# A hybrid decoder layer on one core: prompts' output projection beside the last value pages, samples' projection apart

## The chip, the core and the metric

The kernel runs on one core of a Trainium2 chip. The engines are TensorE (PE), VectorE (DVE), ScalarE (ACT), GpSimd (POOL) and SyncE (SP); each works off its own instructions in order, and they wait for each other through semaphores. SP issues nearly all transfers from HBM; sixteen DMA engines carry them out. The metric is the device time of one execution in microseconds (us).

## The reference, cut to what matters

One layer for a prompt of 512 tokens and 8 sample sequences with one new token each, which have 4096 past tokens in a cache of 128-row pages (32 pages a sequence, 512 KB each for keys and for values). The model width is 2048.

```python
def hybrid_layer(x, prev_pool, prev_conv, prev_ffn, attn_fn, ...):
    xn = rms_norm(x, norm1_g)
    proj = xn @ w_in                                   # 2048 x 5640
    u_pool, h_b, h_c, h_x, q, k, v, f_logit = jnp.split(proj, [...], axis=-1)
    y_pool, pool_state = causal_pool_mix(u_pool, prev_pool, pool_w, pool_scale)    # 512 columns
    conv_out, conv_state = causal_dwconv(h_c * h_x, prev_conv, conv_w)
    y_conv = h_b * conv_out                                                        # 512 columns
    ...
    y_att = attn_fn(q, k, v, logf)                     # 8 heads of 128; samples attend to their pages
    mix = jnp.concatenate([rms_norm(y_pool, g_pool), rms_norm(y_conv, g_conv), rms_norm(y_att, g_att)], axis=-1)
    x = x + mix @ w_o                                  # 2048 x 2048
    xn2 = rms_norm(x, norm2_g)
    a, gate = jnp.split(xn2 @ w_up, 2, axis=-1)        # 2048 x 11264
    a_conv, ffn_state = causal_dwconv(a, prev_ffn, ffn_conv_w)
    x = x + (jax.nn.silu(a_conv + ffn_conv_b) * gate) @ w_down
```

All is float32. The kernel also returns keys, values and states; the change does not touch those.

## The kernel before

**Layout.** Activations lie transposed, as 16 tiles of 128 channels by 520 tokens, 512 of the prompt and 8 of the samples. A float32 product is made of three products in a rounded format: `xh` and `wh` are the rounded values, `xl` and `wl` the rests, and xh·wh + xl·wh + xh·wl is summed in PSUM. A tile of 128 output channels has its 520 tokens in two PSUM banks of 260. SP loads 2 MB of raw weights (`load_raw`, two buffers `wraw`), enough for two output tiles; these are split in four chunks of 128 x 1024 into `wh` by ScalarE (`head`) and `wl` by VectorE (`weight_rest`), into a ring of four chunks. A chunk is 48 matmuls of 260 columns.

**Slots.** All before the FFN is ordered by a loop over slots that every engine's program repeats; in slot s each engine does its part of each item. Slots 2 to 79 are the 80 chunks of the input projection (0 and 1 come before the loop). Slots 81 to 92 are the pool and conv mixers, slots 93 to 148 the eight heads of the prompt's attention, 7 slots each with one stage a slot. `TAIL` is slot 149: from there the norms of the mixed values are made, two tiles a slot on VectorE and ScalarE.

**Pages.** `page_slots` sets in which slot each page is used. Key pages come two a slot in slots 2 to 129 and are worked on by VectorE. Value pages of a sequence come after its softmax, two a slot, in slots 21 to 148, and are two matmuls each on TensorE, with 8 rows of probabilities as the stationary operand and 512 columns moving; four lanes of the array let two pages go together. Keys and values have a ring of four pages each. SP issues in slot order: first a weight load that falls into the slot, then the slot's key and value pages in turn. A page's issue waits until the page four earlier is used (`k_used`, `v_used`).

**The output projection** comes after the loop, for prompt and samples at once: `first_out_tiles` makes the first token half of two tiles, while the samples' part of the mix is finished, then the second half; `out_tiles` the rest, 32 chunks in all. Residual tiles of the input are loaded four at a time. Each finished tile is added to its residual, squared by ScalarE and summed by VectorE for the second norm.

**The FFN** starts with `first_tiles`: as VectorE (`norm`) delivers a normed input tile, TensorE makes for it the products of two output tiles in both token halves, 12 matmuls. Then it runs without a gap for 11 groups.

## Time and profile before

| | |
|---|---|
| runs | 2908.23, 2919.9, 2923.85 us, median 2919.9 |
| the profiled execution | 2925.93 us, its span 2924.0 us |
| mean granted TensorE clock | 0.935 |
| busy in the span | PE 2670.7, DVE 1438.6, ACT 724.5 us |
| moved by DMA | 522.50 MB, mean 179 GB/s |

### The profile page before, as it was taken

What the parts mean: (1) busy time and instruction counts of PE and PEld (TensorE: products, weight loads), DVE (VectorE), ACT (ScalarE), POOL (GpSimd) and SP (SyncE); (2) the same over time, 40 slices, a digit from 0 to 9 for tenths busy, and PEclk for the clock granted to TensorE, in tenths of its full rate; (3) what the DMA queues carried; (4) which work ended last, traced back from release to release, by engine and by line L of the source; (5) the groups of instructions that cost most, each with busy time, mean ns of one, the idle gap of its engine ahead of it and who ended that gap; (6) DMA issues with size and microseconds to landing.
All of it is one profiled execution on the core that took longest, in us unless ns stands there. A gap on an engine that the chain in (4) does not pass through costs nothing.

```text
span 2924.0 us, 51472 instructions
## 1 busy us (share of the span) xinstructions
PE 2670.7 (91%) x20166; PEld 2364.6 (81%) x20166; DVE 1438.6 (49%) x5637; ACT 724.5 (25%) x963; POOL 18.3 (1%) x57
## 2 busy tenths in 40 slices
PE   5999999996677785998999999999999999999998
PEld 3897777784122332998999999999999999999998
DVE  4885556566966723434443434343443434343433
ACT  4321111111222224223322221222222222222221
POOL 0000000000000000000000000000000000000000
PEclk7999999998776777999999999999999999999999
DMA  6789989999999963333222233222233222232221
GB/s 236 251 294 357 330 323 335 352 335 364 344 364 368 350 217 109 121 102 102 87 87 87 87 102 101 87 87 87 87 105 98 87 87 87 88 107 95 87 87 62
DMA packets 270038, 522.50 MB, mean 179 GB/s; under 512 B 14218, under 2 KB 175595, under 8 KB 269252
## 3 DMA queue, kind: packets, MB, share of 16 engines
q1 hardware_dynamic: 247517, 487.37, 47.0%
q10 hardware_dynamic: 20247, 25.73, 2.5%
q0 software_dynamic: 2032, 6.13, 0.5%
q8 instruction: 158, 2.59, 0.4%
q14 instruction: 84, 0.69, 0.1%
HBM read 495.55 MB, written 24.05 MB: 178 GB/s over the span
## 4 chain that ended last, share of the span: by engine, by line
PE 75%; DMA 10%; DVE 6%; SPq 4%; issue 2%; ACT 2%; POOL 0%; ACTq 0%; DVEq 0%; POOLq 0%
PE ps L627 74%; DMA t_r<-in_cache_v 7%; DVE t_work L1579 3%; SPq L530 2%; DMA t_r<-in_cache_k 2%; SPq L528 1%; DMA t_wraw<-in_w_in 1%; PE ps L630 1%; ACT t_wh L1057 1%; DVE t_wl L1418 1%; SPq L517 0%; DVE t_xl L1418 0%; DVE t_auxW L1418 0%; ACT t_xh L1057 0%; DMA t_auxW<-in_pool_w 0%
## 5 line engine op out<-in xcount | busy, mean ns | idle before, releaser
L627 PE MATMUL ps<-t_xh,t_wh 128*128 128x260 f32 x4608 | 948.2, 286 | 44.1 <-DVE t_xl L1418 42.3
L627 PE MATMUL ps<-t_xh,t_wl 128*128 128x260 f32 x4608 | 938.7, 284 | 0.0
L627 PE MATMUL ps<-t_xl,t_wh 128*128 128x260 f32 x4608 | 937.8, 284 | 0.0
L1418 DVE TENSOR_TENSOR t_wl<-t_wraw,t_wh 128x1024 fp32r<-128x1024 f32 x376 | 460.2, 1225 | 908.7 <-ACT t_wh L1057 908.5
L1057 ACT ACTIVATE t_wh<-t_wraw 128x1024 fp32r<-128x1024 f32 x376 | 398.0, 1059 | 1626.2 <-PE ps L627 1626.2
L627 PEld LDWEIGHTS ps<-t_xh,t_wh 128*128 128x128 f32 x4608 | 718.7, 190 | 98.4 <-issue 52.3
L627 PEld LDWEIGHTS ps<-t_xh,t_wl 128*128 128x128 f32 x4608 | 718.3, 190 | 0.0
L627 PEld LDWEIGHTS ps<-t_xl,t_wh 128*128 128x128 f32 x4608 | 717.4, 190 | 0.0
L1579 DVE CUSTOM_DVE_ANT_0 t_work<-t_r,t_work 128x128 f32<-128x128 f32 x2048 | 455.0, 287 | 100.4 <-DMA t_r<-in_cache_k 89.8
L627 PE MATMUL ps<-t_r,t_pr 128*8 128x512 f32 x1024 | 219.6, 692 | 130.1 <-DMA t_r<-in_cache_v 126.1
L627 PE MATMUL ps<-t_hh,t_wh 128*128 128x260 f32 x1408 | 285.3, 284 | 3.4 <-issue 3.4
L627 PE MATMUL ps<-t_hh,t_wl 128*128 128x260 f32 x1408 | 284.3, 283 | 0.0
L627 PE MATMUL ps<-t_hl,t_wh 128*128 128x260 f32 x1408 | 282.6, 282 | 0.0
L1418 DVE TENSOR_TENSOR t_r<-ps,t_r 128x520 f32<-128x520 f32 x176 | 123.1, 699 | 227.0 <-PE ps L627 227.0
L627 PEld LDWEIGHTS ps<-t_hh,t_wh 128*128 128x128 f32 x1408 | 217.7, 189 | 4.3 <-issue 3.7
L627 PEld LDWEIGHTS ps<-t_hl,t_wh 128*128 128x128 f32 x1408 | 216.9, 189 | 0.0
L627 PEld LDWEIGHTS ps<-t_hh,t_wl 128*128 128x128 f32 x1408 | 216.3, 188 | 0.0
L627 PEld LDWEIGHTS ps<-t_r,t_pr 128*8 128x8 f32 x1024 | 20.5, 88 | 226.9 <-DMA t_r<-in_cache_v 200.3
L1579 DVE DVE_READ_ACCUMULATOR2_ANT t_S<- 128x1 f32 x2048 | 168.0, 82 | 0.3
L1422 DVE SCALAR_TENSOR_TENSOR t_work<-t_work 128x8 f32<-128x8 f32 (+1 forms) x176 | 78.3, 487 | 3.1
L1418 DVE TENSOR_TENSOR t_work<-t_work,t_stg 128x520 f32<-128x520 f32 (+1 forms) x47 | 32.7, 696 | 58.3 <-ACT t_stg L1213 44.5
L1057 ACT ACTIVATE t_aux<-ps 128x512 f32<-128x512 f32 (+3 forms) x37 | 21.4, 588 | 148.6 <-PE ps L630 117.2
(234 smaller groups left out, 1115.5 us busy)
## 6 DMA issues: line engine op xcount, KB each, us to landing
t_r<-in_cache_k SPq DMA_DIRECT2D x256, 512.0 KB, 8.0
t_r<-in_cache_v SPq DMA_DIRECT2D x256, 512.0 KB, 7.3
t_wraw<-in_w_up SPq DMA_DIRECT2D x44, 2048.0 KB, 8.0
t_wraw<-in_w_in SPq DMA_DIRECT2D x22, 2048.0 KB, 8.7
t_wraw<-in_w_down SPq DMA_DIRECT2D x22, 2048.0 KB, 7.9
t_wraw<-in_w_o SPq DMA_DIRECT2D x8, 2048.0 KB, 11.9
scr_proj<-t_stg ACTq DMA_DIRECT2D x40, 256.0 KB, 4.8
t_aux<-scr_proj ACTq DMA_DIRECT2D x8, 768.0 KB, 12.4
```

The lines of the kernel that those rows point to most:

```text
L528: g = sp.value_load(ptr[0:1, bass.ds(r * PAGES + p, 1)], min_val=0, max_val=N_POOL - 1)
L530: sp.dma_start(ring[:, p % RING, :], pages[bass.ds(g, 1), :, :].rearrange("a p n -> (a p) n")).then_inc(loads[p % RING], 16)
L627: return pe.matmul(out, lhsT, rhs, start=start, stop=stop)
L630: return pe.transpose(out, in_, ident[0:n, 0:n])
L1057: return act.activation(out, in_, ACT.Copy)
L1418: return dve.tensor_tensor(out, in0, in1, op)
L1422: return dve.scalar_tensor_tensor(out, in0, scalar, in1, ALU.mult, ALU.add)
L1579: last = dve.tensor_tensor_reduce(out=junk[:, h * HD:(h + 1) * HD], in0=kring[:, p % RING, h * HD:(h + 1) * HD], in1=qcur[r % 2][:, h * HD ...
```

## The change

**Pages.** `page_slots` gets other rates: before slot 80 two value pages in every even slot; up to slot 128 two in two slots of three; from then on four in even slots and two in odd ones. The number of value pages by stage:

| slots | before | now |
|---|---|---|
| 21 to 79 | 118 | 58 |
| 80 to 130 (incl.) | 102 | 70 |
| 131 to 148 | 36 | 54 |
| 149 to 151 | 0 | 8 |
| 152 to 174 | 0 | 66 |

**Output projection of the prompt.** It moves into the slot loop: from `OUT0` = slot 152 on each slot has one chunk (`out_chunk`), now of 24 matmuls of 512 columns, without the samples. The norms of the mix take four slots with four tiles each, and the first two chunks go along with them. The residual is loaded whole, in slots 149 and 153, partly into other buffers, from which it is moved to its place later.

**Output projection of the samples.** The samples' normed mix, 8 columns a tile, is now the stationary operand, and the raw weights the moving one, in plain float32. `sample_out` does it for the pool and conv rows, out of each raw load of w_o, in every fourth slot; `sample_out_columns` turns the result back into columns. The attention rows follow when the last pages are done: they are loaded as rows (`out_rows`) and multiplied in `sample_out_attention`, inside the first FFN tiles. Since the samples read the raw weights, a raw buffer may be loaded anew only after them (`ws_full`, named sample_out_full in the order).

**First FFN tiles.** `first_ffn_tiles` takes first the first token half of tile 0 and then of tile 1, and then both second halves; between them stand the samples' products.

**Others.** The probabilities replace the biases in `Eb`, so the exponential of one sequence no longer waits until the pages of the one before are used; the final sample mix moves to slot 176.

```diff
@@ page_slots
-            rate = 4 if at >= TAIL else 2
+            rate = ((2 if at % 2 == 0 else 0) if at < CHUNKS else (2 if at % 3 else 0) if at < k_end[-1] else
+                    (4 if at % 2 == 0 else 2))
...
+OUT0 = TAIL + 3
+OUT_CHUNKS = 32
+SLOTS = OUT0 + OUT_CHUNKS
@@ SP, load_raw and the slot loop
+                if R_O + 2 <= n <= R_F + 1:
+                    sp.wait_ge(ws_full, n - R_O - 1)
                 sp.dma_start(wraw[:, slot, :].rearrange("p (k n) -> p k n", k=k),
                              source[:, :, bass.ds(col, width)]).then_inc(w_loaded[slot], 16)
...
+                n, late = divmod(s - OUT0 + 7, 4)
+                if late == 0 and 2 <= n < 8:
+                    load_raw(R_O + n, n % 2, w_o_v, 2 * n * P)
...
+                if s == TAIL:
+                    sp.wait_ge(k_used, DEC * PAGES + PRIME)
+                    res = scrx.rearrange("k p t -> p k t")
+                    sp.dma_start(xT[:, 0:8, 0:SEQ], res[:, 0:8, 0:SEQ]).then_inc(res_loaded, 16)
...
                 kp, vp = KEYS.get(s, []), VALUES.get(s, [])
@@ PE
+            def out_chunk(c):
+
+                t, half = divmod(c, 2)
+                u = t % 2
...
+                pe.wait_ge(w_lo, CHUNKS + c + 1)
+                for k in range(8):
+                    kt = 8 * half + k
+                    if c < 2:
+                        pe.wait_ge(x_lo, kt + 1)
...
+                    for w, x in ((block_h, xh), (block_h, xl), (block_l, xh)):
+                        last = mm(ps[:, 2 * u, :], w, x[:, kt, 0:SEQ], kt == 0 and w is block_h and x is xh,
+                                  kt == KT - 1 and w is block_l)
+                last.then_inc(w_used, 1)
+
+            def sample_out(n):
+
+                pe.wait_ge(w_loaded[n % 2], 16 * ((R_O + n) // 2 + 2))
...
+                for k in range(8):
+                    lane = 32 * (k % 4)
+                    last = mm(ps[lane:lane + DEC, 5, 0:256], gS[:, k * DEC:(k + 1) * DEC],
+                              wraw[:, n % 2, 256 * k:256 * (k + 1)], k < 4, k >= 4)
+                last.then_inc(ws_full, 1)
...
+            def sample_out_attention(k0, rows):
+
+                for k in (k0, k0 + 1):
+                    for c in range(4):
+                        last = mm(ps[32 * c:32 * c + DEC, 5, :], gS[:, k * DEC:(k + 1) * DEC], rows(k - k0, c),
+                                  k == 8, k == KT - 1)
+                return last
...
+                if s >= OUT0:
+                    c = s - OUT0
+                    out_chunk(c)
+                    if c % 4 == 1:
+                        sample_out(c // 4)
+                    if c % 4 == 3:
+                        sample_out_columns(c // 4)
...
+                if s == LAST + 2:
+                    pe.wait_ge(y_norm, YA_SQ)
+                    mm(ps[:, 3, 64:128], ones[:, :], sqS[:, 64:128]).then_inc(y_norm, 1)
                 for n in VALUES.get(s, []):
@@ PE, first_ffn_tiles
+                            if b == 0:
+                                between(u, kt)
+                                if u == 0:
+                                    pe.wait_ge(n_lo, KT + kt + 1)
...
-            first_tiles(4 * R_F, T_FF // 2 + 1, 16, (0, 1))
+            first_ffn_tiles(4 * R_F)
@@ ACT and DVE, slot loop
+                if s >= OUT0:
+                    c = s - OUT0
+                    head(0, CHUNKS + c + 4)
...
+                    weight_rest(0, CHUNKS + c + 4)
+                    if c % 2 and c >= 3:
+                        out_sum(c // 2 - 1)
+                    if c % 2:
+                        out_tile(c // 2)
+                if s == LAST + 2:
+                    sample_mix()
+                    sample_squares(8, 16)
```

How SP's program stands at the end of the value pages before: `L530` issues a page, `L528` reads its number from the page table, `L517` is a load of raw weights, `L579` one of the residual.

```order
2091 L530 DMA t_r<-in_cache_v 128x1024
2092 L528 TENSOR_LOAD t_ptr
2093 L528 ISA x2
2094 L530 ISA [waits v_page_used]
2095 L530 DMA t_r<-in_cache_v 128x1024
2096 L575 DMA t_work<-in_state_ffn 44x16x128 [waits sample_norm_step]
2097 L579 DMA t_work<-scr_x 128x4x520 [waits x2_ready]
2098 L517 DMA t_wraw<-in_w_o 128x16x256 [waits weight_rest_ready] x2
```

The same engine now, at slot 153: `L545` issues a page, `L543` reads its number, `L532` is the load of raw weights.

```order
1838 L545 DMA t_r<-in_cache_v 128x1024
1839 L543 TENSOR_LOAD t_ptr
1840 L543 ISA x2
1841 L545 ISA [waits v_page_used]
1842 L545 DMA t_r<-in_cache_v 128x1024
1843 L532 DMA t_wraw<-in_w_o 128x16x256 [waits sample_out_full,weight_rest_ready]
1844 L596 DMA t_work<-scr_x 128x2x512 [waits mix_rest_ready]
1845 L543 TENSOR_LOAD t_ptr
1846 L543 ISA x2
1847 L545 ISA [waits v_page_used]
1848 L545 DMA t_r<-in_cache_v 128x1024
```

The loads of w_o came after the last page; now six of them stand among the pages, one in slots 153, 157, 161, 165, 169 and 173 each, ahead of the two pages of that slot, and each waits for the samples' product.

TensorE's program in that slot now; before, the loop ended with slot 148's pages and no chunk stood among them. `t_wraw,t_work` is the samples' product, `t_r,t_work` a value page with its probabilities, `t_quad` the combination of a finished sequence.

```order
2290 L666 MATMUL ps<-t_xh,t_wh 128x512
2291 L666 MATMUL ps<-t_xl,t_wh 128x512
2292 L666 MATMUL ps<-t_xh,t_wl 128x512
2293 L666 MATMUL ps<-t_wraw,t_work 8x256 x8
2294 L666 MATMUL ps<-t_r,t_work 8x512 x4
2295 L666 MATMUL ps<-t_quad,t_work 128x1 x8
2296 L666 MATMUL ps<-t_xh,t_wh 128x512
```

The slot's two pages (four matmuls) follow the samples' product directly, and the next chunk stands behind them.

TensorE's program at the start of the FFN before, where `t_work,t_ones` is the sum of squares of the norm:

```order
3773 L627 MATMUL ps<-t_work,t_ones 128x260 [waits norm_square_summed]
3774 L627 MATMUL ps<-t_work,t_ones 128x260
3775 L627 MATMUL ps<-t_xh,t_wh 128x260 [waits norm_rest_ready,weight_rest_ready,accumulators1_free,accumulators0_free]
3776 L627 MATMUL ps<-t_xh,t_wh 128x260
3777 L627 MATMUL ps<-t_xl,t_wh 128x260 x2
3778 L627 MATMUL ps<-t_xh,t_wl 128x260 x2
3779 L627 MATMUL ps<-t_xh,t_wh 128x260 x2
3780 L627 MATMUL ps<-t_xl,t_wh 128x260 x2
3781 L627 MATMUL ps<-t_xh,t_wl 128x260 x2
3782 L627 MATMUL ps<-t_xh,t_wh 128x260 [waits norm_rest_ready]
```

And now:

```order
3680 L666 MATMUL ps<-t_work,t_ones 128x512 [waits norm_square_summed]
3681 L666 MATMUL ps<-t_xh,t_wh 128x260 [waits norm_rest_ready,weight_rest_ready,accumulators0_free]
3682 L666 MATMUL ps<-t_xl,t_wh 128x260
3683 L666 MATMUL ps<-t_xh,t_wl 128x260
3684 L666 MATMUL ps<-t_wraw,t_work 8x512 [waits weights_loaded1,sample_out_kept,sample_norm_step]
3685 L666 MATMUL ps<-t_wraw,t_work 8x512 x7
3686 L666 MATMUL ps<-t_r,t_work 8x512 [waits v_page_loaded2,v_page_loaded3,v_page_loaded1,v_page_loaded0]
3687 L666 MATMUL ps<-t_r,t_work 8x512 x7
3688 L666 MATMUL ps<-t_xh,t_wh 128x260 [waits norm_rest_ready]
3689 L666 MATMUL ps<-t_xl,t_wh 128x260
3690 L666 MATMUL ps<-t_xh,t_wl 128x260
3691 L666 MATMUL ps<-t_xh,t_wh 128x260 [waits norm_rest_ready]
```

Between two waits for a normed tile stood 12 matmuls, and now three.

## Rows read from the trace of the kernel before

**Rows 1.** Windows: start:end, length, busy and count per engine, PE clock, DMA share, GB/s.

```profile
217.00:688.00 471.00, 441.60 (x3317) 365.46 (x3321) 280.91 (x1971) 80.54 (x120) 0.00 (x0) 0.95 0.93 340
688.00:806.00 118.00, 65.97 (x257) 20.73 (x249) 99.28 (x642) 24.18 (x40) 3.02 (x6) 0.71 0.96 355
806.00:1046.00 240.00, 177.32 (x599) 67.54 (x597) 152.05 (x1155) 61.82 (x114) 0.00 (x0) 0.72 0.92 347
1046.00:1137.00 91.00, 74.83 (x289) 31.51 (x282) 15.56 (x40) 29.29 (x60) 0.00 (x0) 0.77 0.61 208
1137.00:1175.00 38.00, 4.83 (x26) 2.84 (x22) 26.76 (x38) 23.84 (x32) 0.00 (x0) 0.58 0.00 0
1175.00:1363.00 188.00, 187.61 (x1543) 187.47 (x1544) 68.93 (x97) 46.59 (x55) 0.00 (x0) 0.98 0.36 115
1363.00:1401.00 38.00, 27.83 (x210) 26.61 (x208) 26.48 (x41) 18.41 (x27) 0.00 (x0) 0.82 0.17 56
1401.00:2855.00 1454.00, 1453.56 (x12105) 1452.95 (x12106) 589.12 (x872) 345.99 (x385) 0.00 (x0) 1.00 0.28 92
```

**Rows 2.** Timeline of ScalarE: tile 10 and 39 moved out, then a head's keys.

```profile
217.26 0.58 ACT L1154 ACTIVATE t_stg<-ps 128x520 f32<-128x520 f32 x1
...
687.73 0.60 ACT L1154 ACTIVATE t_stg<-ps 128x520 f32<-128x520 f32 x1 [13.01 <-PE ps L627]
...
1046.13 0.38 ACTq L1223 DMA_DIRECT2D out_k_prompt<-t_aux  x1
```

**Rows 3.** Waits from 217 to 688 us: total us, times, longest.

```profile
DVE t_work L1579 <- DMA t_r<-in_cache_k: 32.4, 24, 3.0
PE ps L627 <- DMA t_r<-in_cache_v: 30.1, 23, 2.8
```

**Rows 4.** Timeline of TensorE, slots 72 and 73: value page pairs.

```profile
625.29 1.04 PE L627 MATMUL ps<-t_r,t_pr 128*8 128x512 f32 x8
...
632.21 1.04 PE L627 MATMUL ps<-t_r,t_pr 128*8 128x512 f32 x8
```

**Rows 5.** Chain of waits, 155 to 200 us: weight load issued, next key page lands.

```profile
159.13 0.39 SPq L517
...
160.26 9.47 DMA t_r<-in_cache_k
...
182.73 0.39 SPq L517
...
183.85 8.56 DMA t_r<-in_cache_k
```

**Rows 6.** A page pair at the low clock (timeline); a value page's load (chain).

```profile
1082.01 1.90 PE L627 MATMUL ps<-t_r,t_pr 128*8 128x512 f32 x8
```

```profile
1122.64 4.71 DMA t_r<-in_cache_v
```

**Rows 7.** Timeline of VectorE: first and last norm pieces of the mix.

```profile
1150.59 1.41 DVE L1732 SCALAR_TENSOR_TENSOR t_stg<-t_aux,t_par,t_work 128x512 f32<-128x512 f32 x2
...
1173.98 1.35 DVE L1418 TENSOR_TENSOR t_xl<-t_stg,t_xh 128x512 fp32r<-128x512 f32 x2
```

**Rows 8.** The sample mix on VectorE (timeline); a split on ScalarE (costliest groups).

```profile
1175.25 0.27 DVE L1418 TENSOR_TENSOR t_work<-t_work,t_maxall 128x64 f32<-128x64 f32 x1
...
1178.35 0.29 DVE L1418 TENSOR_TENSOR t_work<-t_aux 128x128 f32<-128x128 f32 x1
```

```profile
L1057 ACT ACTIVATE t_wh<-t_wraw 128x1024 fp32r<-128x1024 f32 x376 | 398.0, 1059 | 1626.2 <-PE ps L627 1626.2
```

**Rows 9.** Timeline at the start of the FFN, VectorE and TensorE.

```profile
1374.94 0.77 PE L627 MATMUL ps<-t_xh,t_wh 128*128 128x260 f32 x2 [5.20 <-DVE t_xl L1418]
...
1378.93 0.76 DVE L1472 SCALAR_TENSOR_TENSOR t_stg<-t_r,t_par,t_work 128x520 f32<-128x520 f32 x1
...
1380.34 0.76 DVE L1472 SCALAR_TENSOR_TENSOR t_stg<-t_r,t_par,t_work 128x520 f32<-128x520 f32 x1
...
1401.44 0.51 PE L627 MATMUL ps<-t_xh,t_wh 128*128 128x260 f32 x2 [1.64 <-ACT t_work L1383]
```

More of the change, by code:

```diff
@@ L69, in page_slots @@
         while done < PAGES:
-            rate = 4 if at >= TAIL else 2
+            rate = ((2 if at % 2 == 0 else 0) if at < CHUNKS else (2 if at % 3 else 0) if at < k_end[-1] else
+                    (4 if at % 2 == 0 else 2))
             take = min(rate, PAGES - done)
-            values[at] = [r * PAGES + done + i for i in range(take)]
+            if take:
+                values[at] = [r * PAGES + done + i for i in range(take)]
             done += take
@@ L79 @@
 KEYS, VALUES, K_END, V_END = page_slots()
-SLOTS = max(V_END[-1] + 3, TAIL + 9)
+OUT0 = TAIL + 3
+OUT_CHUNKS = 32
+SLOTS = OUT0 + OUT_CHUNKS
+LAST = V_END[-1]
+assert LAST + 4 < SLOTS
 K_LAST = {s: r for r, s in enumerate(K_END)}
@@ L662, in norm @@
                 pe.wait_ge(n_sum, norm_first[group] + hi - lo)
-                for c in range(2):
-                    last = mm(ps[:, norm_bank[group] + c, 0:HALF], ones[:, :], sumsq[group][:, c * HALF:(c + 1) * HALF])
+                for c in range(2 if group == 0 else 1):
+                    w = HALF if group == 0 else SEQ
+                    last = mm(ps[:, 4 + c, 0:w], ones[:, :], sumsq[group][:, c * w:(c + 1) * w])
                 last.then_inc(n_full, 1)
@@ L1325, in _ @@
                     mix_rstds((2,))
[L1326 to L1334 removed]
+                if s == TAIL:
+                    for n in range(2):
+                        for b in range(2):
+                            act.wait_ge(h_stored[n][b], 16 * 4)
@@ new lines, in _ @@
+                if TAIL + 1 <= s < TAIL + 5:
+                    for t in range(4 * (s - TAIL - 1), 4 * (s - TAIL)):
+                        mix_head(t)
+                if s >= OUT0:
+                    c = s - OUT0
+                    head(0, CHUNKS + c + 4)
+                    if c % 2 == 0 and c >= 2:
+                        out_square(c // 2 - 1)
+                    if c % 4 == 2:
+                        n = c // 4
+                        act.wait_ge(ws_full, n + 1)
+                        if n:
+                            act.wait_ge(ws_tr, n)
+                        copy(wtmp, ps[:, 5, 0:256]).then_inc(ws_kept, 1)
@@ new lines, in sample_squares, with sample_sums @@
+            def sample_squares(lo, hi):
+                tt(sq3[:, lo:hi], yS[:, lo:hi], yS[:, lo:hi], ALU.mult).then_inc(y_norm, 1)
+                tt(g3[:, lo:hi], yS[:, lo:hi],
+                   par[:, GO + lo:GO + hi].unsqueeze(2).broadcast_to([P, hi - lo, DEC]), ALU.mult)
+            def sample_sums(g0, g1, full):
+                dve.wait_ge(y_norm, full)
+                for g in range(g0, g1):
+                    lo, hi, _ = mix_groups[g]
+                    last = dve.tensor_reduce(rsS[:, g, :], ps[:, 3, lo * DEC:hi * DEC].rearrange("p (k b) -> p b k", b=DEC),
+                                             AX.X, ALU.add)
+                last.then_inc(y_norm, 1)
@@ new lines, in sample_scale, with out_tile @@
+            def sample_scale(g0, g1, ready):
+                dve.wait_ge(y_norm, ready)
+                for g in range(g0, g1):
+                    lo, hi, _ = mix_groups[g]
+                    last = tt(g3[:, lo:hi], g3[:, lo:hi], rsS[:, g:g + 1, :].broadcast_to([P, hi - lo, DEC]), ALU.mult)
+                last.then_inc(y_norm, 1)
+            def out_tile(t):
+                u = t % 2
+                dve.wait_ge(w_used, 4 + CHUNKS + 2 * t + 2)
+                dve.wait_ge(res_loaded, 64)
+                tt(x2(t), ps[:, 2 * u, :], x2(t), ALU.add).then_inc(acc_free[u], 1)
+                dve.wait_ge(acc_free[u], CHUNKS // 4 + 2 + t // 2)
+                dve.sem_inc(x2_ready, 1)
@@ L1739, in _, with out_sum @@
+            def out_sum(t):
+                add_square(1, t % 2, KT + t)
             for s in range(SLOTS):
@@ new lines, in _ @@
+                if s == TAIL + 1:
+                    sample_sums(0, 2, Y_TOT)
+                if s == TAIL + 2:
+                    sample_scale(0, 2, Y_RS)
+                if TAIL + 1 <= s < TAIL + 5:
+                    for t in (4 * (s - TAIL - 1), 4 * (s - TAIL - 1) + 2):
+                        mix_norm(t)
+                        mix_norm(t + 1)
+                        mix_rest(t)
+                        mix_rest(t + 1)
+                if s == TAIL + 5:
+                    step(dve, seq, dve.memset(sumsq[1], 0.0))
```

364 lines of the change are left out of this document (211 added, 153 removed).

## The prediction

> **What bounds the kernel now.** I read the stages first [rows 1], then two marks that date the slots [rows 2], then what each stage waits for [rows 3 to 9]. The input projection has one tile moved out per two slots: tile 10 (slot 21) at 217.26 and tile 39 (slot 79) at 687.73, so 58 slots in 470.5 us, 8.11 us each [rows 2]. In it the DMA engines are busy 0.93 of the time at 340 GB/s [rows 1]; TensorE and VectorE wait for pages [rows 3]. The floor that TensorE itself sets: 12105 matmuls in 1453.6 us of the FFN [rows 1] is 0.120 us for 260 columns, so a weight chunk of 48 takes 5.76 us, and two value pages on top make 6.92 us from one pair to the next [rows 4]: a pair costs 1.16 us. The slots are thus 1.19 us above their floor, for DMA. Head h of the prompt's eight has its keys written in slot 96 + 7h; head 5, slot 131, at 1046.13 [rows 2], and 806 is slot 96 in the same way. From slot 80 to 131 (688 to 1046) the DMA is saturated (355 and 347 GB/s) and TensorE runs at granted clock 0.71; slots 131 to 149 (91 us, 5.06 each) move only 208 GB/s. Then DMA stands still for 38 us of norms, and the output projection is 187.6 us of busy TensorE with 115 GB/s of DMA beside it [rows 1]. So idle DMA lies next to a stage where DMA binds; the change moves pages there. What it pays for that is the question.
>
> **Part 1, slots 21 to 79: 118 value pages become 58.** Of 2.76 MB a slot (340 x 8.11) 0.52 MB goes, one page; at 340 GB/s 6.6 us are left. TensorE's floor falls to 5.76 + 0.58 = 6.34. I take 6.7, a little above both because they nearly meet: 58 x 1.41 = **-82 us**. Ends: at the floor, -103; if the 1.19 us above the floor stays, 7.53 a slot, -34.
>
> **Part 2, slots 80 to 130: 102 value pages become 70.** 32 pages are 16.8 MB, 48 us at 350 GB/s: one end. In the first 16 slots VectorE is busy 99 of 118 us [rows 1], so I take 8 of the 15 us there, and 26 of 33 in the 35 slots after: **-34 us**; other end -10, if the prompt heads' chain, one stage a slot over three engines, holds the pace.
>
> **Part 3, slots 131 to 148: 36 pages become 54.** A pair takes 1.90 us at the low clock [rows 6], nine more pairs 17 us; since four pages now come in even slots through a ring of four, some of their loads (4.71 us, rows 6) show: **+18 us**, between +5 and +32 (nine pairs at 3.5).
>
> **Part 4, TAIL to the end of the output projection, 226 us before.** Chunks 0 and 1 now run as the norms deliver. VectorE does two tiles in 2.7 us, the last at 1173.98 [rows 7]; ahead of the first stand now four splits, and the samples' logarithm and exponential on ScalarE, and the residual's 4 MB are queued ahead of slot 149's pages: the last norm comes some 4 us later, chunk 1 and the first sample product are done at 1181 on before's clock. Then:
> - 30 chunks of 24 matmuls of 512 columns. Their price is not in the trace: 512/2.4 = 0.213 us is the low end, 512/260 of 0.120 = 0.236 the high one. I take 0.219, 5.25 us a chunk, 157.5 us (153 to 170).
> - 64 value pages from slot 153 on, 32 pairs x 1.16 = 37 us. Three combinations of 16 small matmuls, 6 us.
> - The samples' product over pool and conv rows, 8 times: 16 passes of 256 columns on four lanes, as many columns a lane as half a page pair, 1.0 us at most; with the turning into columns, 11 us.
> - **The new wait.** SP loads the next 2 MB of w_o only after sample_out_full, since the samples read the raw weights. That load stands in SP's order ahead of the pages of the very slot in which TensorE makes that product, and TensorE's next work after the product is those pages (the two order pieces of SP and TensorE). SP cannot fetch them early; the load and two pages start together when TensorE is already there. How long a page takes right behind a weight load the trace shows: SP issues at 159.13 and the page lands at 160.26 + 9.47 = 169.73, 10.6 us later; 182.73 to 192.41 is 9.7 [rows 5]. The second page lands 1.5 us after (0.524 MB at 350). So 11 us of standing TensorE, six times (w_o loads 2 to 7): **66 us**. Low end 6 x 4.7 = 28, if the page does not queue behind the load; high 78. Behind such a gap TensorE restarts at the low clock; after the norm gap 192 matmuls took 26.5 us for 23.0, of which 1.6 was another wait [rows 9]: 1.9 lost, six times 11 us.
> - In slot LAST + 2 TensorE waits for the squares of the samples' attention, which VectorE makes after that slot's split: 2.3 us for the split (1.06 on ScalarE, a little more on VectorE), 3.4 us of small steps, 1175.25 to 1178.6 [rows 8], and a table load: 7 us. The residual's last part: 1.5 us.
> Sum 157.5 + 37 + 6 + 11 + 66 + 11 + 7 + 1.5 = 297, end at 1478 where it was at 1363: **+115 us** (+70 to +140).
>
> **Part 5, start of the FFN.** Before, each normed tile fed 12 matmuls (two tiles, both halves), 1.44 us, as long as VectorE's 1.41 per tile [rows 9]: 26.5 us. Now the first pass feeds 3 matmuls per tile: 16 x 1.41 = 22.6 us, then 144 matmuls unhidden, 17.3, and 16 transposes, 1.2, and 1.9 of low clock: 43, **+17**, and +3 where the samples' 32 products (at the low clock some 13 us) overfill the 22.6: **+20** (12 to 28). The wait for the hidden halves and the second w_up load are covered by these 17 us; uncovered they would cost some 5 (a chain like that of rows 8 with two table loads) and 10 us (a load as in rows 5).
>
> **Sum:** -82 - 34 + 18 + 115 + 20 = **+37 us**. Against the profiled execution's 2925.9 us (span 2924.0) that is 2963; it lies 6 us above the median, 2919.9, so I predict **2957**.
>
> A rule of the Trainium skill speaks to the chunk (TensorE: Matmul & The Clock Gate, Back-to-back issue gap): sustained matmuls of 512 columns come every 131 ns, isolated ones every N/2.4 + 2.5. By the first the 30 chunks take 94 us, not 157; the trace shows 120 ns for 260 columns, above what it would give for those. By the second they take 155. Another speaks against the change (TensorEngine Tiling (Array Packing), Key Properties): a switch between full array and column tiles drains the array. The trace has 1.16 us for a pair whose matmuls span 1.04 [rows 4], so 0.12 us a switch; 16 new ones would add 2 us.
>
> **Rivals.**
> - *The early stages pay, the new wait does not bite* (other side). If pages share the engines with the weight load and land in the 4.7 us of rows 6, and the gaps leave the clock up, part 4 is +115 - 38 - 11 = +66; with parts 1 and 2 at -98 and -45, part 3 at +8, part 5 at +17, the sum is -52: 2868. It decides from a landing of about 5 us up: at 11 - 37/6 = 5 us a wait the change is even. For it: the sources are different tensors. Against it: rows 5. 12%.
> - *The early stages do not pay.* The slots stay 1.19 us above the floor (part 1 -34, part 2 -15), because it is the key pages behind the weight load that hold VectorE (32.4 us of its waits) [rows 3]: +104, 3024. Against: 0.93 of DMA. 10%.
> - *A matmul's price hardly grows with its columns.* Were 512 columns as cheap as 260 are, 0.12 us, the 30 chunks would take 86 us: sum -34, 2886. That is the case of the first rule above. Against: at 2.4 GHz 260 columns alone are 0.108 of the 0.120 us, so the price already goes with the columns. 2%.
> - *Sizes off in both directions, ending near nothing*: part 1 -95, part 2 -42, part 4 +100: 0, 2920. 16%.
> - The forecast: 60%, with its own range 2925 to 2990.
>
> **How the numbers follow.** Half a percent, 15 us, is what a measurement here can tell from none. Slower by more: 56 of the forecast's 60, 10 of the second rival, 3 of the near-nothing case: 0.69. Same: 4 + 11 = 0.15. Faster: 12 + 2 + 2 = 0.16. The range cuts a tenth at each end: 2890 to 3000.
>
> **What would show it.** Right: 217 to 688 shrinks to some 390 us at about 330 GB/s; six waits of TensorE for cache_v of 10 to 12 us, one after each sample product, 42 us apart; granted clock about 0.9 in the output projection; the first FFN pass at VectorE's pace. Wrong: waits for value pages of under 5 us there; chunks of the output projection under 5.1 us or over 5.7; slots in the input projection of 7.5 us.

## The result, and the profile after

The kernel before took 2921.9 us and the changed one 2987.8 (medians of four), ratio 1.023 (95% interval 1.019 to 1.027): slower, by 66 us. The two profiled executions differ by 55.8 us of span (2924.0 and 2979.8). The forecast was 2957, slower.

The windows of the changed kernel, cut at the same places of the program as in [rows 1] (stage, length, busy time and count of each engine, TensorE's granted clock, DMA share, GB/s):

```profile
219.00:613.00 394.00, 382.22 (x3040) 343.88 (x3039) 278.95 (x1967) 79.30 (x117) 0.00 (x0) 1.00 0.92 328
613.00:739.00 126.00, 58.99 (x218) 23.85 (x218) 101.15 (x654) 24.25 (x40) 3.24 (x6) 0.62 0.85 298
739.00:935.00 196.00, 146.14 (x499) 63.57 (x491) 149.74 (x1140) 62.15 (x115) 0.00 (x0) 0.76 0.97 355
935.00:1041.00 106.00, 86.11 (x354) 29.91 (x353) 15.72 (x41) 28.25 (x58) 0.00 (x0) 0.84 0.79 271
1041.00:1094.00 53.00, 33.33 (x129) 12.36 (x128) 28.68 (x44) 29.30 (x39) 0.00 (x0) 0.84 0.51 170
1094.00:1398.00 304.00, 237.83 (x1173) 156.45 (x1170) 58.29 (x77) 45.41 (x62) 0.00 (x0) 0.88 0.51 176
1398.00:1458.00 60.00, 46.80 (x303) 34.44 (x304) 31.84 (x56) 23.70 (x34) 0.00 (x0) 0.77 0.52 176
1458.00:2910.00 1452.00, 1452.00 (x12094) 1451.52 (x12093) 585.62 (x864) 344.00 (x382) 0.00 (x0) 1.00 0.28 92
```

Against [rows 1]: 471 us became 394 for slots 21 to 79, and the granted clock rose from 0.95 to 1.00; 358 became 321 for slots 80 to 130; 91 became 106 for slots 131 to 148; the 226 us from TAIL to the projection's end (1137 to 1363) became 357; the 38 us of the FFN's start became 60. So some 114 us were won ahead of slot 131 and 168 lost behind it. In the projection TensorE is busy 238 of 304 us, where it was busy all the time.

Its waits, in the window from 1080 to 1500 us (total us, times, longest):

```profile
PE ps L666 <- DMA t_r<-in_cache_v: 60.4, 6, 11.4
```

and the chain of waits there (start, us, what):

```profile
1094.12 0.39 SPq L532
...
1096.96 8.28 DMA t_r<-in_cache_v
1105.38 34.09 PE ps L666 x180
1139.53 0.39 SPq L532
...
1140.68 8.39 DMA t_r<-in_cache_v
1149.12 32.64 PE ps L666 x164
```

L532 is the load of w_o. It goes out at 1094.12, when the samples' product is done; the pages behind it are issued from 1096.96 on, and the first lands 8.28 us later, while TensorE has nothing else. 45.4 us later the same again, six times in all. In the timeline of TensorE the first of them ends thus:

```profile
1105.38 3.07 PE L666 MATMUL ps<-t_r,t_work 128*8 128x512 f32 x8 [11.36 <-DMA t_r<-in_cache_v]
```

One wait was priced far too low in the forecast, which let the last norm come 4 us later for the residual and the splits together. The tail's start on TensorE, ScalarE and VectorE (timelines):

```profile
1055.69 1.88 PE L666 MATMUL ps<-t_r,t_work 128*8 128x512 f32 x4 [9.26 <-DMA t_r<-in_cache_v]
1057.80 1.88 PE L666 MATMUL ps<-t_r,t_work 128*8 128x512 f32 x4 [0.22 <-DMA t_r<-in_cache_v]
1059.61 1.69 PE L666 MATMUL ps<-t_work,t_ones 128*128 128x512 f32 x2
```

```profile
1061.34 0.69 ACT L1389 ACTIVATE t_work<-ps,t_epsc 128x512 f32<-128x512 f32 x1 [8.69 <-PE ps L666]
```

```profile
1064.94 2.36 DVE L1559 TENSOR_TENSOR t_wl<-t_wraw,t_wh 128x1024 fp32r<-128x1024 f32 x2 [12.08 <-ACT t_wh L1172]
```

Slot 149's pages come 9.26 us late, behind the residual's loads; the ones matmul of the third total stands behind them in TensorE's order, ScalarE waits for it 8.69 us, and VectorE 12.08 for the splits that ScalarE has behind it. So the norm tiles start some 9 us later than they could.

### The profile page after: what moved, and what is told of

The parts are those of the page before. It is cut to its first block, busy times and chain, and to the rows that moved or that the text cites. A ratio compares the mean times of both kernels' runs of the same rounds, so it can differ in the third digit from the quotient of the medians.

```text
span 2979.8 us, 50515 instructions
## 1 busy us (share of the span) xinstructions
PE 2683.3 (90%) x19656; PEld 2328.7 (78%) x19656; DVE 1430.3 (48%) x5629; ACT 731.1 (25%) x979; POOL 18.5 (1%) x57
## 4 chain that ended last, share of the span: by engine, by line
PE 74%; DMA 11%; DVE 7%; SPq 3%; issue 2%; ACT 2%; POOL 0%; ACTq 0%; DVEq 0%; POOLq 0%
PE ps L666 74%; DMA t_r<-in_cache_v 8%; DVE t_work L1722 4%; DMA t_r<-in_cache_k 2%; SPq L545 1%; DMA t_wraw<-in_w_in 1%; SPq L543 1%; PE ps L669 1%; ACT t_wh L1172 1%; DMA t_auxW<-in_pool_w 0%; DVE t_wl L1559 0%; DVE t_xl L1559 0%; SPq L532 0%; DVE t_auxW L1559 0%; DMA t_wraw<-in_w_o 0%
## 5 line engine op out<-in xcount | busy, mean ns | idle before, releaser
L666 PE MATMUL ps<-t_xh,t_wh 128*128 128x260 f32 (+1 forms) x4352 | 947.7, 293 | 16.2 <-DVE t_xl L1559 16.1
L666 PE MATMUL ps<-t_xh,t_wl 128*128 128x260 f32 (+1 forms) x4352 | 936.2, 291 | 0.0
L666 PE MATMUL ps<-t_xl,t_wh 128*128 128x260 f32 (+1 forms) x4352 | 934.9, 290 | 0.0
L666 PEld LDWEIGHTS ps<-t_xh,t_wh 128*128 128x128 f32 x4352 | 685.7, 190 | 90.6 <-issue 51.7
L666 PEld LDWEIGHTS ps<-t_xh,t_wl 128*128 128x128 f32 x4352 | 685.6, 189 | 12.2
L666 PEld LDWEIGHTS ps<-t_xl,t_wh 128*128 128x128 f32 x4352 | 685.0, 189 | 10.4
L666 PE MATMUL ps<-t_r,t_work 128*8 128x512 f32 x1040 | 214.6, 690 | 151.4 <-DMA t_r<-in_cache_v 151.0
L1559 DVE TENSOR_TENSOR t_r<-ps,t_r 128x520 f32<-128x520 f32 (+1 forms) x184 | 128.5, 698 | 234.3 <-PE ps L666 225.6
L666 PEld LDWEIGHTS ps<-t_r,t_work 128*8 128x8 f32 x1040 | 22.3, 89 | 258.0 <-DMA t_r<-in_cache_v 215.3
L666 PE MATMUL ps<-t_aux,t_ones 128*128 128x512 f32 (+4 forms) x96 | 57.5, 704 | 0.3 <-ACT t_aux L1351 0.3
```

What stands on the lines that cost most here:

```text
L666: return pe.matmul(out, lhsT, rhs, start=start, stop=stop)
L1559: return dve.tensor_tensor(out, in0, in1, op)
```

## The experiments

For each kernel I read three lengths from the timelines: when VectorE finishes the tail's first sums (called T), from there to the last 512-column matmul (the projection), and from there to VectorE's first convolution piece (the FFN join). "Stage one" is the time between the moves of tiles 10 and 39.

| kernel | us, median | ratio to before (95%) | T | projection | join |
|---|---|---|---|---|---|
| changed | 2987.8 | 1.023 (1.019 to 1.027) | 1043.2 | 354.3 | 58.3 |
| pages first | 2947.4 | 1.009 (1.006 to 1.012) | 1051.7 | 313.0 | 58.2 |
| product early | 2921.4 | 1.000 (0.998 to 1.002) | 1050.8 | 288.7 | 55.6 |
| old rates | 2947.7 | 1.009 (1.006 to 1.012) | 1135.2 | 228.2 | 58.2 |
| residual late | 2977.7 | 1.019 (1.017 to 1.022) | 1046.8 | 349.4 | 58.2 |
| product early, FFN join | 2915.1 | 0.999 (0.996 to 1.001) | 1047.8 | 293.3 | 50.0 |
| product early, thinner early | 2954.9 | 1.013 (1.010 to 1.016) | 1065.1 | 303.6 | 56.2 |
| product early, totals first | 2916.8 | 0.999 (0.997 to 1.000) | 1048.6 | 281.8 | 58.1 |
| product early, thinner heads | 2923.6 | 1.001 (0.999 to 1.003) | 1012.5 | 322.9 | 58.1 |
| product early, odd slots | 2964.5 | 1.015 (1.011 to 1.019) | 1100.1 | 286.8 | 56.2 |
| three edits | 2905.6 | 0.995 (0.993 to 0.997) | 1040.3 | 277.7 | 49.9 |
| three edits, heads' pages moved | 2914.9 | 0.999 (0.997 to 1.000) | 1034.8 | 292.5 | 50.0 |
| three edits, thinner at even slots | 2905.3 | 0.994 (0.991 to 0.996) | 1040.7 | 288.4 | 51.1 |

The ratio is to the kernel before as it was measured beside each group of runs (medians 2918 to 2923 us).

T scatters: seven of these kernels are the same up to it or nearly so, and have it from 1040.3 to 1051.7. Differences of T under 10 us tell nothing; the lengths behind it are what I compare, and the medians. The projection scatters less, but it does: product early and the same with the FFN join have the same program there and take 288.7 and 293.3 us, so that 5 us of it tell nothing in one pair of profiles.

**Pages first.** The load of w_o goes behind the slot's pages on SP:

```diff
-                n, late = divmod(s - OUT0 + 7, 4)
-                if late == 0 and 2 <= n < 8:
-                    load_raw(R_O + n, n % 2, w_o_v, 2 * n * P)
                 kp, vp = KEYS.get(s, []), VALUES.get(s, [])
...
+                n, late = divmod(s - OUT0 + 7, 4)
+                if late == 0 and 2 <= n < 8:
+                    load_raw(R_O + n, n % 2, w_o_v, 2 * n * P)
```

> The changed kernel with one edit: in each of the six slots that load weights for the projection, SP issues the weight load behind the slot's two pages instead of ahead of them. Theory (the wait is order on SP's queue: the pages stand behind a load that waits for the samples' product): the pages of that slot are then there, the load holds up only the four pages of the next slot, and those are wanted 6.5 us later (two page pairs and a chunk of 5.6 us). Each of the six waits goes from about 10 us to 3 to 4 us, together -37, and the low clock behind them gives back some 3 to 5: about 2940 in place of 2980 (ratio to the kernel before 1.006 to 1.012 in place of 1.023). Rival A (the pages are late because the 2 MB load takes the HBM's bandwidth, whatever the order): the waits move by a slot and keep their length, ratio 1.02 to 1.025. Rival B (the six waits do not set the end, since PE would wait for weights in the same place): no change.

Measured 2947, 40 us less than the changed kernel; the projection is 41 us shorter. The waits from 1080 to 1500 us:

```profile
PE ps L666 <- DMA t_r<-in_cache_v: 21.9, 9, 4.7
```

Mere order on one queue was worth 38 us of waits; had bandwidth been short, the same bytes would have waited as long.

**Product early.**

```diff
-                    if c % 4 == 1:
-                        sample_out(c // 4)
-                    if c % 4 == 3:
-                        sample_out_columns(c // 4)
+                    if c == 2 or (c % 4 == 0 and c):
+                        sample_out_columns(c // 4)
+                    if c == 0 or (c % 4 == 2 and c < 30):
+                        sample_out((c + 2) // 4)
@@ ACT
-                    if c % 4 == 2:
-                        n = c // 4
+                    if c == 1 or (c % 4 == 3 and c < 31):
+                        n = (c + 1) // 4
```

> The changed kernel with the samples' products moved three slots earlier (products at chunks 0, 2, 6, 10, ... instead of 1, 5, 9, ..., their copy and their column products with them), SP's order untouched. Theory: the load that stands ahead of the pages then finds its semaphore long set, the six waits of 60.4 us in all for the value pages fall to under 5, and the clock's recovery behind them gives back about 10: -60 to -75, so 2905 to 2920 us, ratio 0.995 to 1.000. Rival A (the wait is for HBM bandwidth): still six waits of 8 to 10 us, ratio 1.02 or more. Rival B (the load would wait as long for w_lo, VectorE's half of the weights' split): SP stands at the same place for the other semaphore, the waits fall to 5 or so, ratio 1.01.

Measured 2921, 66 us less, with no load and no page moved. The waits from 1089 to 1340 us:

```profile
PE ps L666 <- DMA t_r<-in_cache_v: 7.6, 8, 5.2
```

The six waits are gone, 65.6 us of the projection with them, and so is all of the slowdown: the new wait decided the sign. What the new form costs besides is then paid for by what the moved pages win. Rival B's second semaphore does not show.

**Old rates.** The value pages stand as before, the new projection has none beside it:

```diff
-            rate = ((2 if at % 2 == 0 else 0) if at < CHUNKS else (2 if at % 3 else 0) if at < k_end[-1] else
-                    (4 if at % 2 == 0 else 2))
+            rate = 4 if at >= TAIL else 2
...
-LAST = V_END[-1]
+LAST = 174
```

> The changed kernel with the value pages placed as in the kernel before (two a slot, four after the heads): all are done by slot 148, and the prompts' output projection runs with no page beside it. The samples' side is untouched. Theory (early stages pay about 98 us together, and what stands beside the projection costs more than that): the heads end about 98 us later, at about 1137 of the profile's time, and the projection from there takes 357 less 37 for 32 page pairs, 6 for quads, 60 for the six waits and about 12 of clock: about 240. The span is 2980 + 98 - 117 = about 2960, ratio 1.012 to 1.018. Rival (the projection's own form, a samples' product apart with its waits and 512-column matmuls, is what costs): the waits stay in some form and the end is 3000 or later, ratio 1.03 or more. If the spreading in the early stages was worth nothing: 2865.

Measured 2948, below the 2958 to 2975 expected. T comes 92 us later (98 expected), and the projection takes 228.2 us (240 expected). Before, TAIL to the projection's end was 226 [rows 1]: the new form of it, samples apart and 512 columns a matmul, costs and saves next to nothing by itself up to there; all the rest of its 354 us are the pages and what waits for them. Against product early the moved pages win 84 us ahead of T and give 60 back, 26 net by the medians (the samples' product stands later in this kernel, but with no page beside it nothing waits behind the load).

The kernel is still 24 us slower than the one before. Its last matmul of the projection starts at 1363.38 and that of the kernel before at 1362.35, while the spans are 2945.5 and 2924.0 us: 20 of the 21.5 us of difference come behind the projection, at the start of the FFN. That is part 5 of the forecast, and nothing pays for it here.

**Residual late.** The three residual loads of slot 149 stand behind the pages of slot 150:

```diff
-                if s == TAIL:
-                    sp.wait_ge(k_used, DEC * PAGES + PRIME)
...
                 kp, vp = KEYS.get(s, []), VALUES.get(s, [])
...
+                if s == TAIL + 1:
+                    sp.wait_ge(k_used, DEC * PAGES + PRIME)
```

> The changed kernel with the three residual loads of the tail's first slot (4 MB, ahead of the pages of slot 149 on SP) moved behind the pages of slot 150. Theory: the 9.3 us that TensorE waits for the first four pages of the tail goes, -6 to -9, unless the norm's tiles (VectorE's pace, last one at 1088) set that stretch; then -2 to -4, since the first projection chunk waits for the norm anyway. Rival: the residual comes late for the first output tile (VectorE at chunk 1), +3 to +8.

Measured 2978, 10 below the changed kernel, with intervals that overlap; the projection is 4.9 us shorter, no more than its scatter. The wait did not go, it moved two slots down, to the pages now behind the residual:

```profile
1069.65 1.88 PE L666 MATMUL ps<-t_r,t_work 128*8 128x512 f32 x4 [11.31 <-DMA t_r<-in_cache_v]
```

There the ones matmul is already ahead of it, and the norm runs meanwhile.

**Product early, totals first.**

```diff
-                    mix_totals((0, 1))
+                    mix_totals((0, 1, 2))
...
-                if s == TAIL + 1:
-                    mix_totals((2,))
@@ ACT
-                    mix_rstds((0, 1))
-                if s == TAIL + 1:
-                    mix_rstds((2,))
+                    mix_rstds((0, 1, 2))
```

> The kernel with the early samples' product, and the third total of the mix norm (ones matmul at slot TAIL+1, behind the four pages of slot TAIL) put beside the first two, ahead of those pages; ScalarE's logarithm and exponential of it with it. Theory (the norm starts 9 us late since its last total waits in TensorE's order behind pages that wait behind the residual load, and the projection's first chunks go at the norm's pace): the norm's first tile comes 6 to 9 us earlier and the projection with it, -5 to -8, ratio 0.997. Rival (the pages' wait is only moved into the first chunks, which then wait for pages as they now wait for tiles): 0 to -3, ratio 0.999 to 1.000.

The projection fell from 288.7 to 281.8 us, 6.9, as the theory has it; the median by 4.5, which neither the intervals nor the projection's scatter tells from nothing. With the two kernels that have the FFN join as well the picture is firmer: 288.7 and 293.3 us without this edit, 281.8 and 277.7 with it. The third logarithm now follows the second without a wait:

```profile
1051.33 0.69 ACT L1387 ACTIVATE t_work<-ps,t_epsc 128x512 f32<-128x512 f32 x1 [0.17 <-PE ps L666]
1052.19 0.69 ACT L1387 ACTIVATE t_work<-ps,t_epsc 128x512 f32<-128x512 f32 x1 [0.17 <-PE ps L666]
```

**Product early, FFN join.** The products over rows 8 to 11, with their waits, leave `between(0, 1)` and stand ahead of the norm's total.

```diff
+            sample_out_attention(8, lambda k, c: wraw[:, 1, 2048 * k + 512 * c:2048 * k + 512 * (c + 1)])
...
             norm(1)
...
+                for kt in range(KT):
+                    between(0, kt)
+                    pe.wait_ge(n_lo, KT + kt + 1)
+                    for u in range(2):
+                        for w, x in ((block_h, xh), (block_h, xl), (block_l, xh)):
+                            mm(ps[:, 2 * u, 0:HALF], w, x[:, kt, 0:HALF],
...
+                between(1, 0)
```

> The kernel with the early samples' product, and one edit at the FFN's start: each normed tile is multiplied for both first FFN tiles at once (6 matmuls instead of 3), so that the second tile's 48 matmuls do not run after the first's; and the samples' products over the attention's rows 8 to 11 stand ahead of the norm's total, in the 12 us in which TensorE has nothing, so that the load of rows 14 and 15 starts earlier. Theory (the join costs 23 us because the first pass goes at VectorE's pace and the second pass stands behind it unhidden): the second pass's 144 half matmuls, 17.3 us, go under VectorE's tiles (1.4 us each, against 0.72 us for six matmuls at the full clock, about 1.3 at the low one): -10 to -16 against 2921, so 2905 to 2911, ratio 0.994 to 0.997. Rival (the end of the join is set by the samples' chain of rows 14, columns, norm, which was hidden by the second pass): 0 to -5, ratio 0.998 to 1.000.

The join fell by 5.6 us, the median by 6.3, less than the 10 to 16 expected. My reckoning was wrong: of the 144 matmuls behind the first pass this edit hides the 48 of tile 1's first half, 5.8 us at 0.12; the 96 of the second halves still wait for the samples, whose chain now shows. The rival had that chain, and its ratio, 0.998 to 1.000, is the measured one (0.999), at the end of its 0 to 5 us:

```profile
1379.99 0.58 PE L666 MATMUL ps<-t_xh,t_wh 128*128 128x260 f32 x1 [2.12 <-DVE t_xl L1564]
```

**Product early, thinner early.**

```diff
-            rate = ((2 if at % 2 == 0 else 0) if at < CHUNKS else (2 if at % 3 else 0) if at < k_end[-1] else
-                    (4 if at % 2 == 0 else 2))
+            rate = ((2 if at % 3 == 0 else 0) if at < CHUNKS else (2 if at % 3 else 0) if at < k_end[-1] else
+                    (4 if at % 2 == 0 or (at >= TAIL and at % 8 == 1) else 2))
```

> The kernel with the early samples' product, and the value pages of the first stage thinned once more: two every third slot instead of every second up to slot 79 (40 pages instead of 58), the 18 moved beside the output projection (92 instead of 74). Theory A (TensorE's floor: in the first stage it was busy 382 of 394 us, so a page taken away there gives back only its own page pair's half, 0.5 us): -9 there, +10 in the projection, no change, ratio 0.998 to 1.003. Theory B (the slope of the last step holds, 76 us for 60 pages, 1.27 us a page): -23 + 10 = -13, ratio 0.995.

Both theories fell: 2955, 33 us slower than product early with 18 pages fewer in stage one, which took 410.7 us (219.30 to 629.99) and not 394. The windows of two bad slots, and of two good ones behind them:

```profile
307.00:327.00 20.00, 17.44 (x111) 14.64 (x112) 12.10 (x86) 2.63 (x5) 0.00 (x0) 0.83 0.64 242
327.00:340.00 13.00, 13.00 (x109) 12.01 (x109) 8.64 (x53) 2.94 (x6) 0.00 (x0) 1.00 0.99 346
```

The bad pairs of slots, 20 us for 13, begin at 219, 307, 390, 475 and 563: every twelfth slot, where a page slot (a multiple of 3) meets a weight load (slots 9, 13, 17, ...). There SP issues the 2 MB of w_in first and the pages behind it (timeline of SP), and TensorE waits for them:

```profile
296.89 0.39 SPq L532 DMA_DIRECT2D t_wraw<-in_w_in  x1
...
300.13 0.33 SPq L545 DMA_DIRECT2D t_r<-in_cache_v  x1
```

```profile
308.03 1.03 PE L666 MATMUL ps<-t_r,t_work 128*8 128x512 f32 x4 [1.99 <-DMA t_r<-in_cache_v]
310.59 1.88 PE L666 MATMUL ps<-t_r,t_work 128*8 128x512 f32 x4 [1.53 <-DMA t_r<-in_cache_v]
```

These are the slot's two pages, one after the other: four passes are one page. The second already runs at the low clock (1.88 us for 1.03), and two pages that are there together need only 1.04 us for both [rows 4]. In the changed kernel pages stand in even slots and weight loads in odd ones: they never meet. That gave a new theory, which the next run tests.

**Product early, odd slots.** `2 if at % 2 == 0 else 0` up to slot 79 becomes `2 if at % 2 else 0`, nothing else.

> The kernel with the early samples' product, and one parity changed: up to slot 79 the two value pages stand in every odd slot instead of every even one. The number of pages hardly changes (60 instead of 58 there, 72 instead of 74 beside the projection); the weight loads of that stage stand in slots 9, 13, 17, ..., so that half of the page slots now share a slot with a weight load and none did before. Theory (in the thinner-early kernel the page slots that met a weight load cost 7 to 8 us each, by waits for the pages and TensorE's clock at 0.83 after them; so the stage needs its pages away from the weight loads, not only few): 14 such slots cost 3 to 7 us each, the stage grows from 394 to 440 to 490 us, and the kernel from 2921 to 2965 to 3015, ratio 1.015 to 1.03. Rival (the number of pages sets the stage, and the thinner-early kernel lost by its period of three alone): no change, ratio 0.998 to 1.003.

Measured 2965, ratio 1.015, at the near end of what the theory gave. Stage one takes 446.6 us (220.69 to 667.28) with 60 pages, 394.4 with 58 at even slots, and took 470.5 with 118 [rows 2]. Of the 52 us between the first two, some 2 or 3 are the two pages more, at 1.27 us a page. 15 of its slots now meet a weight load, 3.5 us each. The waits and the window from 219 to 613:

```profile
PE ps L666 <- DMA t_r<-in_cache_v: 40.4, 25, 3.4
```

```profile
219.00:613.00 394.00, 353.59 (x2612) 306.22 (x2612) 240.84 (x1661) 71.96 (x104) 0.00 (x0) 0.94 0.78 291
```

The clock is at 0.94, as before the change, with DMA at 0.78 of its time and 291 GB/s. So of the 76 us that stage one won, 24 are had with the thinned pages at odd slots, and the other 52, or nearly so, only with these pages away from the weight loads.

**Product early, thinner heads.** The rates become: even slots up to 79; `2 if at % 2` up to slot 128; 2 up to slot 148; then 4.

> The kernel with the early samples' product, and the value pages of slots 80 to 130 thinned from 70 to 52 and of slots 131 to 148 from 54 to 36, the 36 moved beside the projection (110 instead of 74; four a slot up to slot 176). Theory (slots 80 to 130 are bound by HBM at 355 GB/s, 0.52 MB a page being 1.48 us; slots 131 to 148 pay about 0.8 us a page; beside the projection a page costs TensorE about 0.55 us, and the queue has room at 214 GB/s): -26 - 15 + 20 = -21, so 2900, ratio 0.993. Rival (four pages a slot and the weights, 2.6 MB in 8 us, are at the HBM's limit, and pages wait there): the gain is given back, ratio 0.998 to 1.003.

Measured 2924, no gain. T comes 38 us earlier, about the 41 that the expectation has, but the projection takes 34 us more for its 36 pages, 0.95 us each where I had 0.55. The rival's result was right: with four pages a slot TensorE waits for pages. Two slots that follow each other (timeline), the first with its four pages late, the second with all four there:

```profile
1179.22 1.03 PE L666 MATMUL ps<-t_r,t_work 128*8 128x512 f32 x4 [1.66 <-DMA t_r<-in_cache_v]
1180.50 1.03 PE L666 MATMUL ps<-t_r,t_work 128*8 128x512 f32 x4 [0.25 <-DMA t_r<-in_cache_v]
1181.73 1.03 PE L666 MATMUL ps<-t_r,t_work 128*8 128x512 f32 x4 [0.20 <-DMA t_r<-in_cache_v]
1182.99 1.03 PE L666 MATMUL ps<-t_r,t_work 128*8 128x512 f32 x4 [0.23 <-DMA t_r<-in_cache_v]
...
1190.60 1.90 PE L666 MATMUL ps<-t_r,t_work 128*8 128x512 f32 x16
```

The waits, 2.3 us, are half of the loss. Late pages come one by one, each takes 1.03 us alone, and the four need 4.8 us from 1179.22 on; in the next slot four take 1.90 us, since the lanes of the array take two at a time. The granted clock is 1.00 in both stretches (1179 to 1184, 1190.5 to 1192.5). That the HBM is at its limit here, as the rival has it, is not shown: the stage moves 239 GB/s in the mean and 268 to 294 where its pages stand, and other stages move 355.

**Three edits.** Product early, FFN join and totals first together.

> The changed kernel with three edits together: the early samples' product, the FFN join with six matmuls a tile, and the third norm total ahead of the pages. The two small ones gave -6 and -5 against the first alone and lie in stages 300 us apart: if they add, 2921 - 11 = 2910, ratio 0.996. If either is only the scatter of the medians, 2915 to 2917, ratio 0.998.

Measured 2906, ratio 0.995 (0.993 to 0.997): 13 us faster than the kernel before (2918.3 beside it) and 82 faster than the changed one. The small edits add, and the 2915 to 2917 of mere scatter are outside the interval.

**Three edits, heads' pages moved.** 16 pages from slots 80 to 130 and 2 from 131 to 148 beside the projection.

> The three edits together, and the value pages of slots 80 to 130 thinned from 70 to 54, the pages beside the projection raised from 74 to 92 (three to four a slot, 3.25 on average, up to slot 177). Theory (a page in slots 80 to 130 costs 1.2 to 1.5 us, by HBM, and one beside the projection 0.55 us as long as three to four a slot stay under the HBM's limit): -16 x 1.2 + 18 x 0.55 = -9 to -14 against the three edits, so 2896 to 2901, ratio 0.992. Rival (beside the projection a further page costs as much as it did in the kernel with four a slot, 36 pages for about 42 us, 1.17 us each): no change against the three edits, ratio 0.996.

Measured 2915, 9 us more than three edits. T is 5.5 us earlier, no more than its scatter, and the projection 14.8 longer: 0.8 us a page again. Neither price was right, 0.55 or 1.17, and both results were too good: the rival's was no change.

**Three edits, thinner at even slots.** `at % 8 in (0, 2, 4)` in place of `at % 2 == 0`.

> The three edits together, and the first stage's pages thinned without touching their parity: three of every four even slots up to slot 79 (42 pages instead of 58), none of which meets a weight load (slots 9, 13, 17, ...); 16 pages move beside the projection (90 instead of 74). Theory (once no page slot meets a weight load, the stage is at TensorE's floor, busy 382 of 394 us, and a page there costs its half pair of 0.5 us and no more): the stage goes from 394 to about 386 us, the projection takes back 16 x 0.55 to 16 x 1.17, that is 9 to 19, and the kernel is at 2906 to 2917, ratio 0.995 to 0.999. Rival (thinning itself pays 1.27 us a page): the stage goes to 374 us and the kernel to 2895 to 2905, ratio 0.992 to 0.995. If thinning does harm in itself, as in the thinner-early kernel: the stage over 400 us, the kernel over 2925.

Stage one takes 381.2 us (220.62 to 601.77), where three edits takes 391.9 (217.97 to 609.88) and the changed kernel 394.4. So thinning away from the weight loads does no harm: it gives 0.7 to 0.8 us a page, between the theory's 0.5 and the rival's 1.27. With as few pages at a period of three slots, five of which met a weight load, the stage took 410.7. The projection takes 10.7 us back (288.4 for 277.7), 0.7 us a page, and the time is that of three edits, 2905 (ratio 0.994, 0.991 to 0.996). Here the exchange is even; T does not show the 11 us of stage one (1040.7 for 1040.3), which is within its scatter.

## Why the prediction was right, and where it was not

The forecast's sign, its main mechanism and its range (2890 to 3000) held; 2957 is 31 us below the measured 2988, and the range's upper end only 12 above it. Its own sum, +37, stands against +56 in the profiled executions; the last 10 are what the medians differ more than these do. By its steps:

- **Part 1**, -82: measured -76 (6.80 us a slot, 6.7 forecast). The size was right and the reason incomplete. I took the 1.19 us above the floor for DMA bandwidth; the odd-slots kernel shows that some 50 of the 76 us hang on the pages' distance from the weight loads: the order on SP, late pages that come singly, and the clock behind each wait. The forecast did not ask in which slots the pages would stand; that the change had put them in even ones was luck for this term. At odd slots it would have been -24, less than even the -34 of the rival "the early stages do not pay".
- **Part 2**, -34: measured -37, but split otherwise: the first 16 slots lost 7 us instead of winning 8, the 35 after won 45 instead of 26.
- **Part 3**, +18: measured +15.
- **Part 4**, +115: measured +131. The six waits were as forecast in place, order and number, 60.4 us for 66 (9.6 to 11.4 each); the product-early kernel shows that without them the slowdown is gone. Behind each the two late pages took 3.0 to 3.1 us where two take 1.04, together the 12 us that the forecast had as 11 of low clock. Two terms were too small. The first sample product was done 53 us after TAIL and not 44, by the third total behind the late pages; I had the residual ahead of these pages and counted no price for what stood behind them. And a chunk's price: matmuls of 512 columns come 0.233 us apart, not 0.219,

```profile
1092.17 0.40 PE L666 MATMUL ps<-t_xh,t_wh 128*128 128x512 f32 x1
1092.41 0.39 PE L666 MATMUL ps<-t_xl,t_wh 128*128 128x512 f32 x1
1092.64 0.40 PE L666 MATMUL ps<-t_xh,t_wl 128*128 128x512 f32 x1
```

  which is 5.6 us a chunk and 168 us for 30: +10 on that term. The page pairs were too dear: four pages stand 1.83 us between two chunks here too, so that the 64 are some 30 us for 37. With all this the sum comes to about 121 of the 131 us; the rest is not assigned. The high bound of the chunk, in proportion to the columns (0.236), was nearly the right one. The Trainium skill (TensorE: Matmul & The Clock Gate, Back-to-back issue gap) gives 131 ns for sustained matmuls of 512 columns. This kernel's rows show 233 ns.
- **Part 5**, +20: measured +22. A wait for the last rows of w_o, 2.79 us at 1425.80, stood in no term and is about what was missing; no run takes it away alone.
- The wait at LAST + 2 was 5.8 us for 7.

The signs named for a right forecast came: stage one at 394 us and 328 GB/s, six waits after the sample products, 43.6 us apart in the mean (1094.12 to 1312.07 in five steps), granted clock 0.88. One sign came short: waits of 10 to 12 us were named, and five of the six were 9.6 to 10.1. The first rival (the wait does not bite) decided from 5 us a wait; they were 10.

What stays open: why the first 16 slots after stage one lost 7 us; and how the 60 us that the 74 pages add to the projection in the product-early kernel split into page pairs, clock and waits (at the 1.16 us a pair of [rows 4] the pages alone are 43, at the 1.83 us that four stand between two chunks in the thinner-heads kernel, 1190.60 to 1192.43, they are 34).

## What to carry to other kernels

A load that waits for a consumer must not stand, in a queue issued in order, ahead of the small loads that the same engine wants next: either move the consumer some slots earlier (here three slots, 66 us) or the load behind the small ones (40 us). Before moving transfers for bandwidth's sake, look at which slots they share with large loads: nearly the same number of pages one slot over was worth 43 us. And a reduction that gates a whole stage goes ahead of work that may wait for a transfer.

## What the runs showed that was not expected

- Less DMA traffic can be slower: 18 pages fewer in stage one, at a period of three slots instead of two, made it 16 us longer, because five slots then met a weight load; 16 fewer at even slots made it 11 to 13 us shorter.
- A late page costs more than its wait. Pages that come singly take 1.03 us each, where four together take 1.90. And waits of 2 and 1.5 us were followed by TensorE at the lower of its two levels, a pair of slots with a mean granted clock of 0.83 for 1.00 and 20 us for 13; in the odd-slots kernel 40.4 us of waits up to 613 came with a clock of 0.94.
- Beside the projection a further page cost 0.7 to 0.95 us of projection time from about three pages a slot on (16, 18, 18 and 36 pages added 10.7, 14.8, 14.9 and 34.2 us), though the DMA engines moved only 239 GB/s there (268 to 294 in the stretches with pages), where other stages show 355.
